# The delta rule's slots rearranged on VectorE, with the short convolution's first tap on ScalarE

**Profile.** How to read it: one execution, slowest core, us unless ns; L and a number is a source line. 1 busy time by engine, 2 the same in 40 slices (tenths; PEclk the granted TensorE clock), 3 DMA queues, 4 the chain that set the end, 5 groups by cost and what they waited for, 6 DMA issues and landing times. The chain is left out here.

```text
span 2367.3 us, 24479 instructions
## 1 busy us (share of the span) xinstructions
PE 2175.3 (92%) x8320; PEld 1303.0 (55%) x8320; DVE 1026.5 (43%) x2286; ACT 641.8 (27%) x1569; POOL 588.6 (25%) x721
## 2 busy tenths in 40 slices
PE   5999998878999998989888799999999889999987
PEld 3566665556666666666665544444444544444433
DVE  5444444466667676676765311012123512111116
ACT  3333332333444444544442310000000011111110
POOL 7203400022424242434333201030113112321110
PEclk9999998998999999999999899999999989999999
DMA  7302101111121202020211225220225158888835
GB/s 254 86 4 60 37 27 41 48 29 40 35 62 33 64 26 64 25 64 26 63 47 49 70 102 194 87 91 14 70 90 196 80 207 326 336 321 311 321 130 217
DMA packets 130687, 257.09 MB, mean 109 GB/s; under 512 B 70992, under 2 KB 92816, under 8 KB 116992
## 3 DMA queue, kind: packets, MB, share of 16 engines
q1 hardware_dynamic: 114032, 235.48, 29.1%
q0 software_dynamic: 16528, 20.00, 2.7%
HBM read 236.36 MB, written 37.92 MB: 116 GB/s over the span
## 5 line engine op out<-in xcount | busy, mean ns | idle before, releaser
L1058 PE MATMUL gdn_bank<-hT,w_head 128*128 128x347 f32 (+2 forms) x1408 | 483.4, 489 | 11.5 <-ACT arena L1273 5.0
L1058 PEld LDWEIGHTS gdn_bank<-hT,w_head 128*128 128x128 f32 x1408 | 260.0, 193 | 165.0 <-issue 59.1
L2463 PE MATMUL tail_bank<-arena 128*128 128x512 f32 x544 | 244.1, 603 | 2.2 <-DVE arena L2189 1.2
L2303 PE MATMUL tail_bank<-hT,arena 128*128 128x512 f32 x448 | 194.6, 592 | 0.0
L449 PE MATMUL front_bank<-hT,arena 128*128 128x347 f32 (+5 forms) x512 | 179.2, 496 | 0.0
L2463 PEld LDWEIGHTS tail_bank<-arena 128*128 128x128 f32 x544 | 102.6, 194 | 120.0 <-issue 120.0
L1749 POOL TENSOR_TENSOR arena<-arena 128x128 f32<-128x128 f32 x128 | 76.6, 619 | 294.2 <-ACT arena L1386 259.1
L2303 PEld LDWEIGHTS tail_bank<-hT,arena 128*128 128x128 f32 x448 | 85.0, 190 | 105.1 <-issue 104.8
L307 POOL DMA_DIRECT2D arena<-in_bias x192 | 101.9, 540 | 149.5 <-DVE arena L689 147.5
L1473 DVE SCALAR_TENSOR_TENSOR arena<-arena,colv 128x1040 f32<-128x1040 f32 x96 | 129.9, 1353 | 1.9
L449 PEld LDWEIGHTS front_bank<-hT,arena 128*128 128x128 f32 x512 | 95.0, 194 | 56.8 <-issue 26.3
(11 more groups left out here) (349 smaller groups left out, 3480.6 us busy)
## 6 DMA issues: line engine op xcount, KB each, us to landing
arena<-in_w_gate_up SPq DMA_DIRECT2D x34, 2048.0 KB, 8.6
arena<-in_w_down SPq DMA_DIRECT2D x34, 1024.0 KB, 11.9
w_head<-in_w_gdn SPq DMA_DIRECT2D x32, 512.0 KB, 4.1
arena<-in_w_merge SPq DMA_DIRECT2D x16, 1024.0 KB, 5.1
arena<-in_w_merge SPq DMA_DIRECT2D x16, 768.0 KB, 4.3
arena<-s_rows SPq DMA_DIRECT2D x8, 1024.0 KB, 6.7
arena<-s_rows SPq DMA_DIRECT2D x128, 64.0 KB, 3.5
arena<-s_y SPq DMA_DIRECT2D x8, 1024.0 KB, 11.9
```

The source lines that it names most:

```text
L1058: ins = pe.matmul(abank(n)[:, 0:hi - lo], w[:, ld % 2, c, :], hT[:, c, lo:hi], start=(c == 0), stop=(c == DC - 1))
L2303: ins = pe.matmul(bank[q][:, :], w_gate[:, DC * q + c, :], hT[:, c, META + HALF * k:META + HALF * k + HALF], start=(c == 0), stop=(c == DC ...
L2463: ins = pe.matmul(bank[2 + b % 2][:, :], xT[:, b % 2, c, :], w_up[b % RING][:, c, :], start=(c == 0), stop=(c == DC - 1))
```

**Starting point.**

| | before |
|---|---|
| time, median of 3 runs | 2373.36 us (2366.94 to 2375.13) |
| profiled execution | 2369.12 us, span 2367.3 us |
| TensorE busy over the span | 2175.3 us (92%) |
| VectorE busy | 1026.5 us (43%) |
| ScalarE busy | 641.8 us (27%) |
| TensorE busy in 720 to 780 us / in 780 to 840 us | 57.16 / 53.39 of 60 us |
| VectorE busy in the same two stretches | 37.54 / 44.77 us |
| ScalarE busy in the same two stretches | 30.70 / 25.18 us |
| TensorE busy in 480 to 540 us / in 1260 to 1320 us | 43.33 / 49.98 of 60 us |

**Computes.**

```python
def centred_conv(x, w):               # depthwise, 5 taps, over 1040 tokens
    pad = GDN_CONV // 2
    return lax.conv_general_dilated(x, w[:, None, :].astype(x.dtype), window_strides=(1,),
                                    padding=((pad, pad),), ...)
...
    qkv = jax.nn.silu(centred_conv(jnp.concatenate([q, k, v], axis=-1), conv_w)).astype(jnp.float32)
    q = l2_normalize(q.reshape(B, L, H, dh)) * (dh ** -0.5)
    k = l2_normalize(k.reshape(B, L, H, dh))
...
def chunk_gated_delta(q, k, v, g, beta):
    gc = jnp.cumsum(g, axis=-1)
    decay = jnp.exp(jnp.where(tri, gc[..., :, None] - gc[..., None, :], -jnp.inf))
    kb = k * beta[..., None]
    m = jnp.where(strict, jnp.einsum('bhnid,bhnjd->bhnij', kb, k) * decay, 0.0)
    sol = lax.linalg.triangular_solve(jnp.eye(C, dtype=q.dtype) + m, rhs, left_side=True,
                                      lower=True, unit_diagonal=True)
...
    def step(S, inp):
        v_new = u_c - jnp.einsum('bhcd,bhde->bhce', w_c, S)
        o_c = jnp.einsum('bhcd,bhde->bhce', qd_c, S) + jnp.einsum('bhij,bhje->bhie', a_c, v_new)
        S = S * gl_c[..., None, None] + jnp.einsum('bhcd,bhce->bhde', kd_c, v_new)
```

**Modification.** On VectorE the convolution had five operations for each of q, k and v (tap 0 a multiplication, taps 1 to 4 a multiply-add each), dealt to three slots as taps 0 and 1, 2 and 3, 4. Tap 0 now is a scaled copy on ScalarE, in the slot in which the last piece of the projection is copied, ahead of the norms of slot 17. The other four are dealt as 1 / 2 / 3 and 4 for the first and third of the three and as 1 and 2 / 3 / 4 for the second. The two masks of the first doubling level (`sides`) go from slot 13 to slot 14 on VectorE, behind the scan phase. Half of the arguments of the decays (`args(.., 0)`) goes from slot 0 to the last slot of the round before. The first SiLU goes behind the block substitution in slot 9. On TensorE the sums of the squared keys (`key_sums`) go behind the projection's matmuls of slot 10.

```diff
--- before.py
+++ after.py
@@ -906,11 +906,12 @@
         tok = lambda t: slice(META + P * t, META + P * (t + 1))
         real = lambda t: slice(P * t, P * (t + 1))
         batch = lambda b: slice(NI * b, NI * (b + 1))
-        level_of = lambda t: ((t - 14) // 3 + BASE, (t - 14) % 3) if 14 <= t < 14 + 3 * (LEVELS - BASE) else (0, 0)
+        START = 14
+        level_of = lambda t: ((t - START) // 3 + BASE, (t - START) % 3) if START <= t < START + 3 * (LEVELS - BASE) else (0, 0)
 
         w_in = [sem(f"w_head_in{k}") for k in range(2)]
         a_done, a_read = sem("piece_done"), sem("piece_copied")
-        pads, conv = sem("pads_zero"), sem("conv_step")
+        pads, tap, conv = sem("pads_zero"), sem("first_tap"), sem("conv_step")
         tanhd, silu, squared, rn = sem("tanh_done"), sem("silu_done"), sem("squared"), sem("norms")
         k_sum, k_log = sem("key_sums"), sem("key_logs")
         kq_in, mkv_in, z_th, z_in = sem("k_q_in"), sem("meta_k_v_in"), sem("z_tanh"), sem("z_gate_in")
@@ -1005,7 +1006,7 @@
                         fetch_solved(i - 1)
                     if i == GH and t == 2:
 
-                        sp.wait_ge(conv, 15 * GH)
+                        sp.wait_ge(conv, 12 * GH)
                         sp.wait_ge(kq_in, 2 * GH)
                         gate_weights(0)
                     if i == GH + 1 and t == 1:
@@ -1224,12 +1225,12 @@
                         gates(0, 2 * (t - 5), 2 * (t - 5) + 2)
                     if b and t % 2 == 0 and 2 <= t <= 2 * META_USES:
                         meta(i, (t - 2) // 2)
-                    if a and t == 10:
-                        key_sums(i)
                     if a and t == 16:
                         query_sums(i, (0,))
                     if a and t < 18:
                         project(i, t // 6, t // 2 % 3, t % 2)
+                    if a and t == 10:
+                        key_sums(i)
                     if a and t == 17:
                         query_sums(i, (1, 2))
                     if c and 18 <= t < 22:
@@ -1267,7 +1268,7 @@
                         if om < 2:
                             act.wait_ge(kq_in, 2 * o + om + 1)
                         else:
-                            act.wait_ge(conv, 15 * o + 15)
+                            act.wait_ge(conv, 12 * o + 12)
                     lo, hi = CHUNK[k]
                     src = read(n)
                     act.activation(raw[:, q % 2, 2 + lo:2 + hi], src[:, 0:hi - lo], ACT.Copy).then_inc(a_read, 1)
@@ -1276,8 +1277,19 @@
                         act.wait_ge(o_fin, 2 * (i - 2))
                     act.activation(zb[:, HALF * k:HALF * (k + 1)], read(n)[:, :], ACT.Copy).then_inc(a_read, 1)
 
+
+            def first_tap(i, m):
+                act.wait_ge(a_read, copied("p", i, m, 2))
+                if m == 0 and i >= 3:
+                    act.wait_ge(sp_d, TT * (i - 2))
+                    act.wait_ge(qd_d, 16 * (i - 2))
+                if m == 2 and i >= 2:
+                    act.wait_ge(turned, 4 * (i - 1))
+                dst = kq[:, i % 3, m, :] if m < 2 else vv[:, i % 2, :]
+                act.activation(dst, raw[:, (3 * i + m) % 2, 0:L], ACT.Copy, scale=V("conv")[:, 15 * i + 5 * m:15 * i + 5 * m + 1]).then_inc(tap, 1)
+
             def tanh(i, m):
-                act.wait_ge(conv, 15 * i + 5 * m + 5)
+                act.wait_ge(conv, 12 * i + 4 * m + 4)
                 dst = kq[:, i % 3, m, :] if m < 2 else vv[:, i % 2, :]
 
                 if m:
@@ -1432,6 +1444,8 @@
                         query_norms(i, (0,))
                     if a and t < 18 and t % 2 == 1:
                         fetch(i, t // 6, t // 2 % 3)
+                        if t % 6 == 5:
+                            first_tap(i, t // 6)
                     if a and t == 17:
                         query_norms(i, (1, 2))
                     if c and t in (19, 21):
@@ -1460,17 +1474,11 @@
                 src = raw[:, (3 * i + m) % 2, :]
                 dst = kq[:, i % 3, m, :] if m < 2 else vv[:, i % 2, :]
                 for j in js:
-                    if j == 0:
-                        v.wait_ge(a_read, copied("p", i, m, 2))
-                        if m == 0 and i >= 3:
-                            v.wait_ge(sp_d, TT * (i - 2))
-                            v.wait_ge(qd_d, 16 * (i - 2))
-                        if m == 2 and i >= 2:
-                            v.wait_ge(turned, 4 * (i - 1))
-                        v.tensor_scalar(dst, src[:, 0:L], taps[:, 0:1], None, ALU.mult).then_inc(conv, 1)
+                    if j == 1:
+                        v.wait_ge(tap, 3 * i + m + 1)
                     else:
-                        v.wait_ge(conv, 15 * i + 5 * m + j)
-                        v.scalar_tensor_tensor(dst, src[:, j:j + L], taps[:, j:j + 1], dst, ALU.mult, ALU.add).then_inc(conv, 1)
+                        v.wait_ge(conv, 12 * i + 4 * m + j - 1)
+                    v.scalar_tensor_tensor(dst, src[:, j:j + L], taps[:, j:j + 1], dst, ALU.mult, ALU.add).then_inc(conv, 1)
 
             def silu_of(i, m):
                 v.wait_ge(tanhd, 3 * i + m + 1)
@@ -1595,8 +1603,6 @@
                 if h >= 2:
                     v.wait_ge(u_d, 16 * (h - 1))
                 v.transpose(ft[:, h % 2, :, :], f_[:, :, :]).then_inc(ft_up, 2)
-                for bt in range(2):
-                    sides(h, BASE, bt)
 
             def sides(h, k, bt):
                 bs = batch(bt)
@@ -1680,13 +1686,16 @@
                         scan(i - 2, t // 3, t % 3)
                     if f and t == 3:
                         finish(i)
+                    if b and t == START:
+                        for bt in range(2):
+                            sides(i - 1, BASE, bt)
                     if b and t == 2:
                         meta_start(i - 1)
                     if b and t in (6, 10, 14):
                         meta_level(i - 1, (t - 2) // 4)
                     if a and t in (6, 7, 8, 12, 13, 14, 18, 19, 20):
-                        convolve(i, t // 6 - 1, ((0, 1), (2, 3), (4,))[t % 6])
-                    if a and t in (9, 15, 21):
+                        convolve(i, t // 6 - 1, (((1,), (2,), (3, 4)), ((1, 2), (3,), (4,)), ((1,), (2,), (3, 4)))[t // 6 - 1][t % 6])
+                    if a and t in (15, 21):
                         silu_of(i, t // 6 - 1)
                     if a and t in (11, 17):
                         normed(i, t // 6 - 1)
@@ -1695,7 +1704,6 @@
                     if b:
                         k, at_level = level_of(t)
                         if t == 0:
-                            args(i - 1, 0)
                             args(i - 1, 1)
                         elif t in (1, 2):
                             weighed(i - 1, t - 1)
@@ -1709,6 +1717,10 @@
                             spread_blocks(i - 1)
                         elif k and at_level:
                             level_up(i - 1, k, at_level - 1)
+                    if a and t == 9:
+                        silu_of(i, 0)
+                    if a and t == TICKS - 1:
+                        args(i, 0)
 
         @block.gpsimd
         def _(g):
```

**Outcome.** Run time stayed within half a per cent, up by 0.49%.

| | before | after |
|---|---|---|
| time, median of 5 runs each | 2373.36 us (2365.98 to 2375.13) | 2382.66 us (2381.99 to 2383.98) |
| ratio to before | | 1.0049, 95% interval 1.0035 to 1.0063 |
| profiled execution, span | 2367.3 us | 2380.9 us |
| TensorE / VectorE / ScalarE busy | 2175.3 / 1026.5 / 641.8 us | 2186.3 / 1014.4 / 664.6 us |

The ratio is worth 11.6 us; the two medians lie 9.3 us apart, since two of the five runs of the kernel before were short ones (2366 to 2367 us) and the ratio weighs all of them. VectorE does less work and ScalarE more, as written; TensorE does the same work and the kernel is longer. (The 11.0 us by which TensorE's busy time grew lie nearly all in the projection, L1058 before and L1059 after, 483.4 against 494.3 us for the same 1408 matmuls: they are longer where the granted clock is low.)

What follows compares the result with a forecast made beforehand. TensorE was taken to set the pace, with 53.8 us of its waits as the ceiling. Gains of 12, 8 and 5 us less 7 us gave 18 us, so 2356 us, range 2338 to 2371 us.

Steps and rivals of the forecast that it cites:

- The pace of the stage: In the delta rule TensorE, busy 53 to 57 of 60 us a full round, sets the pace; only its idle time counts.
- The arguments: Half the decays' arguments no longer stands between a head's first scan phases: 12 of the 16.2 us state-update wait gained.
- The taps: Masks and one tap leave slot 13, tap 0 leaves slot 6: 8 of the 17.2 us residual wait gained.
- The loss of 7 us: Tap 0 on ScalarE, estimated 1.2 us, stands before the query norms and second level's copies: 7 us taken off.
- SiLU and key sums: Key sums behind four matmuls, their SiLU behind substitution taking nearly as long: 5 of the 13.9 us wait gained.
- The masks: Masks behind a scan phase right before their reader: nothing counted of the first level's 6.5 us wait, small loss possible.
- strongest case for a slower kernel: Slot 14 masks cost 1.9 us, tap delays second level 1.2 us, in 8 heads: 25 us loss, 12 gain, 2386 us.

**Why the prediction was wrong.**

It said 2356 us (its gain of 18 us gives 2355.4) with 72% for faster; the change made the kernel slower by 0.49% (0.35 to 0.63%), 11.6 us by the ratio and 9.3 us by the medians (2373.36 to 2382.66 us). Of the 24 slots of a round, those named here count from the start of one phase of the scan on TensorE to the start of the next; a full round is one in which all stages are under way, and there are five. The main cause is the half of the decays' arguments that went to the last slot of the round, where it stands ahead of the residual for which the scan's second phase then waits 0.86 us a round: with it alone put back to slot 0, the changed kernel's ratio to before fell from 1.0049 to 1.0014, which is 8 us (6.0 us by the medians), and its slots 0 and 1 took 9.09 us again instead of 10.18. The second is the masks of the first level: with them put back as well, the ratio was 0.9997, another 4 us (3.1 us by the medians; the two intervals meet), and TensorE's wait of 1.1 us at the first level went. Nothing was left of either gain or loss, within the interval of 0.14% to either side.

**The pace of the stage.** It said that TensorE sets it and only TensorE's idle time can be had. That held: VectorE has 12.1 us less to do and the kernel is slower.

**The arguments: the step that failed.** The prediction counted 12 us of gain, since it took the wait of a scan's first phase for the state update (16.2 us, once a head, about 2 us) for one caused by the arguments in slot 0. The number of times and the size fitted, but the place wasn't looked up. The wait lies at the start of slot 9, behind the convolution and the block substitution of slots 6 to 8, and the arguments don't touch it: moved alone in the kernel before, they left it at 2.3 us. What shortened it in the changed kernel, from 2.3 to 1.45 us, is the new dealing of the taps, below. Around slot 0 TensorE did not wait for VectorE in any full round. At the start of a round VectorE's list was, before:

```profile
764.67 1.27 DVE L1486 SCALAR_TENSOR_TENSOR arena<-arena 128x1024 f32<-128x1024 f32 x1
765.86 1.00 DVE L1628 SCALAR_TENSOR_TENSOR arena<-arena,tab,con 128x128 f32<-128x128 f32 x2
766.79 0.60 DVE L1640 SCALAR_TENSOR_TENSOR arena<-gdn_bank,tab,arena 128x128 f32<-128x128 f32 x2
767.31 0.86 DVE L1530 TENSOR_SCALAR arena<-arena,tab 128x128 f32<-128x128 f32 x4
```

and after the change:

```profile
767.82 1.27 DVE L1494 SCALAR_TENSOR_TENSOR arena<-arena 128x1024 f32<-128x1024 f32 x1
769.01 1.51 DVE L1538 TENSOR_SCALAR arena<-arena,tab 128x128 f32<-128x128 f32 x4
770.55 1.14 DVE L1543 SCALAR_TENSOR_TENSOR arena<-arena,tab 128x128 f32<-128x128 f32 x4
771.61 0.61 DVE L1634 SCALAR_TENSOR_TENSOR arena<-arena,tab,con 128x128 f32<-128x128 f32 x2
772.13 0.60 DVE L1646 SCALAR_TENSOR_TENSOR arena<-gdn_bank,tab,arena 128x128 f32<-128x128 f32 x2
```

The residual (L1640, now L1646) stood ahead of the arguments and now stands behind half of them. It was ready at 767.4 us and TensorE came for it at 768.7, so it had 1.3 us to spare. VectorE's list in front of it grew by 2.65 us of arguments, and as the operation behind them took 0.61 instead of 1.00 us, the residual came 2.2 us later against the line at the top of both lists. Less the 1.3 us, that is the wait of 0.86 us. TensorE's last two slots of a round are 1.7 and 1.5 us long, since nothing is projected in them, so there was no time to hide it in. TensorE before, and after:

```profile
768.71 0.61 PE L1177 MATMUL gdn_bank<-arena 128*128 128x128 f32 x4
```

```profile
770.13 1.89 PE L1117 MATMUL gdn_bank<-arena 128*128 128x256 f32 x8
772.88 0.68 PE L1178 MATMUL gdn_bank<-arena 128*128 128x128 f32 x4 [0.86 <-DVE arena L1646]
```

Slots 0 and 1 grew from 9.09 to 10.18 us in every full round.

**The taps.** It counted 8 us from fewer waits of the scan's second phase for the residual, which took 17.2 us in all. Only 4.0 of them, 0.80 in each of five full rounds, lay where a tap was taken away; the other 13.2 us lie in the last two rounds of scans, from 1219 us on, where nothing is convolved. Here too a total was credited without its place. From slot 6 to the residual of slot 9 VectorE's list ran with no idle time, and the waits of slots 9 and 10 follow its whole length, however the taps are dealt inside: the third and fourth tap together in slot 8 took 0.87 us from slot 9's wait and gave 1.34 us to slot 10's. Only the length counts, and it grew. The tap took 0.78 us off, but on ScalarE it stands ahead of a copy for which VectorE waits in slot 6. ScalarE before, and after:

```profile
792.17 0.46 ACT L1273 ACTIVATE arena<-gdn_bank 128x346 f32<-128x346 f32 x1 [1.88 <-PE gdn_bank L1058]
792.53 0.41 ACT L1386 ACTIVATE arena<-arena 128x256 f32<-128x256 f32 x1
792.87 0.22 ACT L1348 ACTIVATE arena<-gdn_bank 64x64 f32<-64x64 f32 x1
```

```profile
796.42 0.46 ACT L1274 ACTIVATE arena<-gdn_bank 128x346 f32<-128x346 f32 x1 [1.88 <-PE gdn_bank L1059]
796.92 1.16 ACT L1289 ACTIVATE arena<-arena,colv 128x1040 f32<-128x1040 f32 x1
797.99 0.40 ACT L1398 ACTIVATE arena<-arena 128x256 f32<-128x256 f32 x1
798.29 0.20 ACT L1360 ACTIVATE arena<-gdn_bank 64x64 f32<-64x64 f32 x1
```

The copy ends 2.1 us behind the start of the first line's group instead of 0.9, VectorE waits 1.04 us for it (before, it ran on without idle time) and some of its operations take longer (0.57 instead of 0.42 us for one of the substitution's first), and the two waits together rose from 3.12 to 3.59 us. They did the same when the tap alone was moved in the kernel before (2.79 and 0.80 us), and went back to 3.12 us when the tap alone was put back in the changed kernel. By the time the tap counts for little: with it alone put back the changed kernel took 2383.34 us, and with it alone moved the kernel before took 1.0007 (0.9995 to 1.0018) of its time. The loss of 7 us that the prediction set against it, by the query norms and the second level, didn't show: slots 16 to 21 are the same to 0.1 us.

**SiLU and key sums.** It counted 5 us of the 13.9 us for which the key sums waited, 1.4 us of it in each full round; the total fell to 2.7 us. Where the clock is whole, slot 10 is 0.36 us shorter and slot 12 is 0.37 us longer, with a wait for one of ScalarE's copies: nothing is gained. Where the granted clock falls in slot 10, the order helps: the slot took 6.6 to 6.7 us in three full rounds of the changed kernel and 7.9 to 8.2 us in three of the kernel before, as the low clock now falls on the projection's matmuls while the key sums would have to wait anyway. No kernel with this part alone was run.

**The masks.** It counted nothing and called a small loss possible, which is what came: with the masks behind the scan phase of slot 14 the first level waits 1.1 to 1.2 us, slot 14 is 1.3 to 1.4 us longer and slot 15 is 0.8 us shorter, 0.5 to 0.6 us a round, 4 us in all. The prediction's strongest case for a slower kernel, 2386 us, had the first level wait for the masks by 1.9 us and the tap delay the second level by 1.2 us in each head. Its time is 3 us from the measured one by luck: the masks cost a third of that, the tap delayed no second level, and it kept the arguments among the gains, where most of the loss was.

**The sum.** A full round takes 113.8 us against 111.6 with the clock whole: 1.1 us by the arguments, 0.5 to 0.6 by the masks, and 0.5 to 0.6 by slots 8 to 12. In its profiles the kernel before lost some of this lead again by a clock that fell in its slot 10 in three of five full rounds, 1.4 to 1.7 us each. By these profiles, one or two of each kernel, that is why the tap and the other small parts left behind in the kernel with arguments and masks put back (112.2 to 112.3 us a round) cost nothing in the time, 0.9997, and why the arguments moved alone in the kernel before cost 1.1 us a round in slots 0 and 1 and nothing in the time (0.9999): there the clock fell in slot 9, in front of two waits. That it does so in every execution is not shown. So what a part costs depends on what stands beside it: undone in the changed kernel the arguments' move was worth 8 us, made alone it cost none.

**What to carry to other kernels.**

Before a wait that a change is to remove is counted as a gain, look up where in the round it lies, by the timeline around one of its occurrences, and read what the waiting-for engine did in front of it: a count of once a head and a size of 2 us fitted two places here, and the change worked on the one without a wait. When work is moved to a slot that looks free on one engine, look at what comes next in that engine's list and how soon the bottleneck will ask for it: two short slots of TensorE turned 2.65 us of VectorE's work into a wait of 0.86 us. Where an engine's list runs without idle time up to what the bottleneck waits for, the order inside doesn't change the sum of the waits, and work taken from it counts only if the engine that takes it over doesn't then owe it something that is due at the same time.

**What the runs showed of the hardware.**

In the kernel before the granted clock fell to half (1.2 of 2.4 GHz) for 3.4 us after a stretch in which TensorE was busy for 1.24 of 3.4 us, and what that cost depended on where it fell: 1.4 to 1.7 us in slot 10 (7.9 to 8.2 instead of 6.5 us), and with the arguments moved alone next to nothing in slots 9 and 10 (10.43 instead of 10.4 us), where it took the place of a wait of 0.80 us and of 0.6 us of the next one. The Trainium skill, TensorE: Matmul & The Clock Gate, section Terms, puts the penalty of a throttled stretch near its length times the share of pulses left out; for 3.4 us at half clock that is an estimate of 1.7 us. The trace agrees for slot 10, and for the matmuls themselves in slot 9 (4.19 instead of 2.50 us); the time of slots 9 and 10 together differs, since TensorE had waits there to lose.

Four argument operations took 1.51 us in the last slot and 0.86 us in slot 0. GpSimd's timeline of the changed kernel beside the first four (769.01 to 770.52 us on VectorE):

```profile
767.55 1.85 POOL L1761 TENSOR_TENSOR arena<-arena 128x128 f32<-128x128 f32 x2 [3.52 <-PE gdn_bank L1194]
769.36 0.87 POOL L1769 TENSOR_TENSOR arena<-arena,con 128x128 f32<-128x128 f32 x2
```

GpSimd is busy there and idle beside the later ones. In the kernel before, the operation that stood in this place beside GpSimd took 1.00 us, and behind GpSimd's work the same one takes 0.61. By the Trainium skill, SBUF — State Buffer, section Who interferes with whom, a tensor_scalar can take a port pair that VectorE shares with GpSimd, and whoever comes second blocks for the other's whole instruction. The 0.65 us agree with that in sign and place; no run here took GpSimd's work away, so the cause is not shown.
